# Moving the GLA norm's sum of squares from GpSimd into TensorE matmuls, and re-slotting the work around it, in a Mamba-2/GLA/MoE decoder step

## The chip, the cores and the metric

One core of one Trainium2 chip runs the whole program as one launch. The metric is device time in microseconds (us). Engines: TensorE (PE), VectorE (DVE), ScalarE (ACT), GpSimd (POOL), and SyncE (SP), whose queue issues nearly all DMAs. Each engine runs its own instruction list in order; they meet only at semaphores.

## What is computed

One decoder layer over 320 tokens (256 of a prompt, 64 of eight sampled sequences), float32, width 1024. After a norm and one wide input projection, a Mamba-2 (SSD) branch and a gated-linear-attention (GLA) branch run side by side; they are merged, and a mixture of experts follows. What the change touches is the norm of the GLA output and the start of the SSD branch:

```
z, xbc, dt, q, k, v, r, glr, ga, gb = split(h @ w_in)
xbc = silu(causal_conv(xbc))                  # xs, B, C of the SSD branch
o, gla_new = gla_chunked(q, k, v, lg, state)  # 4 heads x 256 values per token
o = rms_norm(o, gla_norm_w)                   # mean of squares over the 256 values of a head
o = o * silu(r)
cs = cumsum(dt * a);  decay = exp(cs_i - cs_j) masked;  cb = C_i . B_j
y = (cb * decay) @ (x * dt) + (C . state) * exp(cs)
```

## The kernel before

**Layout.** Features lie on the 128 partitions and the 320 tokens along the free dimension: `oF` holds the GLA output as 8 tiles of 128 x 320, two per head. Weights stream through `ring`, six slots of 1 MB, loaded by SP in a fixed order. One call of `proj(g)` (L827) multiplies one 128-column tile of a weight chunk with all 320 tokens: eight matmuls into `pjA` or `pjB`, and ACT's `evac(g)` copies the result out. PE may run ahead of `evac` by one tile. A float32 matmul shows as two records in the trace.

**The second stage** is a loop over 32 slots `s` that each engine writes out for itself, so that the slot number alone sets the order of work on an engine. In slot `s` PE does `proj(16 + s)`, then `ada` (L836, odd slots) or `ada_turn` (L846, even slots) for the conditioning vectors, then what is pinned to that slot: `dt_proj` at 20, `sums` at 22, the turned B matrices `b_turn(0..2)` at 24 to 26 (L1056, L1059, all three through PSUM `bank0`), the sums over partitions of the squared GLA output at 25 (L1117, against a matrix of ones, result in four banks `b[1]` to `b[4]`), and the first `cb` at 27 (L1071 to L1075, into `b[3]`). An odd slot's `ada` first waits for `s_mod`, which DVE raises in the even slots. ACT does `evac(16 + s)`, in odd slots `ada_copy` (L1585), at 12, 16, ... a Silu over four conv tiles (L1698), and here the square `osq` of `oF` (L1721) at 22, the copies `bT` of the turned B matrices (L1725) at 24 to 26, and the square root `rsg` (L1728) at 27. DVE does one tile of the causal convolution per slot (`conv(s - 9)`, five instructions from L2217 to L2224), the mean plus epsilon at 26 (L2287), `masked_cb(0)` at 28, then the reciprocals (L2295) and the scaling of `oF` (L2300) at 28 to 31, and at even slots the sum that raises `s_mod` (L2305). POOL adds the squares of a head's two tiles at 23 (L1980), so that PE sees one tile per head.

`conv(ct)` reads a double-buffered row; `evac` of a conv tile waits until the convolution two tiles back is done.

**The third stage** loops over 16 pairs of SSD heads `q`. PE: `proj`, `state_read(q)` (L1149, reads a state that SP loads by `ssd_in(q)`), two matmuls for the final state (L1166, L1167), then the output matmuls (L1176), which wait for `s_M`: both `masked(q)` products of DVE (L2336). DVE per pair: `scaled(q)` (L2316, x times dt from PSUM), `differences(q)` (L2327, six instructions), `masked(q)`, `outputs(q)`. ACT's `decays(q)` (L1743) stands between differences and masked. POOL follows `scaled` with three products (L2010 to L2014) and one of 1024 columns (L2019). `ssd_in(0)` and `ssd_in(1)` wait until the scaled `oF` is done, as does POOL's product with silu(r) at q = 1 (L2025).

Semaphore names used below: `s_osq` (squares), `s_oss` (their sums on PE), `s_onv` (DVE's steps of the norm), `s_osd` (square root), `s_btr`/`s_btc` (B turned/copied), `s_M` (masked).

Of the kernel before, what the change touches and what calls it, by code (L numbers as in the profile page):

```python
# [19 lines left out]
ALU = mybir.AluOpType  # L20
# [10 lines left out]
T = NP_ + NSAMP  # L31
# [5 lines left out]
GH, GDK, GDV = 4, 128, 256  # L37
# [5 lines left out]
EPS = 1e-6  # L43
# [106 lines left out]
def build(nc, d):  # L150

    ctx = ExitStack()
    with ctx:
# [184 lines left out]
        osq = regA[:, 0:KT * T].rearrange("p (k t) -> p k t", t=T)  # L338
        rsg = gF
# [12 lines left out]
        ones = cst[:, C_ONE:C_ONE + P]  # L352
# [67 lines left out]
        s_oc = sem("s_oc")  # L420
# [3 lines left out]
        s_gpfc = sem("s_gpfc")  # L424
# [186 lines left out]
        def _(sp):  # L611
# [20 lines left out]
            def ssd_in(q):  # L632
                if q >= 2:
                    sp.wait_ge(s_rd, GH + q - 1)
                    sp.wait_ge(s_sm, q - 1)
                else:
                    sp.wait_ge(s_onv, 16)
                    sp.wait_ge(s_gp, NL * GH)
                sp.dma_start(sn[:, q % 2], d["ss"][q]).then_inc(s_sin[q % 2], 16)

# [175 lines left out]
        def _(pe):  # L816
# [246 lines left out]
            def cb(g):  # L1063

                if g == 0:
                    pe.wait_ge(s_slu, 2)
                    pe.wait_ge(s_onv, GH)
                else:
                    pe.wait_ge(s_sa, 4 * g - 2)
                for c0, win in windows(bcFw, g):  # L1070
                    pe.matmul(b[3][c0:c0 + QUAD, NP_:T], win, bcF[:, 4 + g, NP_:T], start=True, stop=True,  # L1071
                              tile_position=(0, c0))
                for c0, c1, rows in TT[:2]:
                    pe.matmul(b[3][:, c0:c1], bcF[:, g, c0:c1], bcF[:, 4 + g, c0:c1], start=True, stop=True)
                pe.matmul(b[3][:, T:T + P], bcF[:, g, 0:P], bcF[:, 4 + g, P:2 * P],  # L1075
                          start=True, stop=True).then_inc(s_cb, 1)

            for s in range(N2):
                proj(16 + s)
                for hd in range(GH):  # L1080
                    if s == F_SLOT[hd] + 1:
                        gla_read(hd)
                    if s == F_SLOT[hd] + 2:
                        gla_prompt(hd)
                if s % 2:
                    pe.wait_ge(s_mod, 1 + s // 2)
                    ada(C_P2 + s, b[5])
                elif s:
                    ada_turn(7 + s // 2, b[5][:, 256:256 + 2 * NSEQ])
                for j in (2 * s, 2 * s + 1):  # L1090
                    if j < NL * GH:
                        level(j)
                for hd in range(GH):
                    if s == F_SLOT[hd]:
                        kd_turn(hd)
                    if s == F_SLOT[hd] + 1:
                        gla_o(hd)
                    if s == F_SLOT[hd] + 2:
                        gla_state(hd, 0)
                    if s == F_SLOT[hd] + 3:  # L1100
                        gla_state(hd, 1)
                if s == 20:
                    dt_proj()
                if s == 22:
                    sums()
                if 24 <= s < 27:
                    b_turn(s - 24)
                if s == 27:
                    cb(0)
                if s == 25:  # L1110

                    pe.wait_ge(s_osq, 3)
                    pe.wait_ge(s_csa, 4)
                    pe.wait_ge(s_dtv, 6)
                    pe.wait_ge(s_gpfc, GH)
                    for hd in range(GH):
                        pe.matmul(b[1 + hd][:, 0:T], ones, osq[:, 2 * hd, :], start=True, stop=True).then_inc(s_oss, 1)  # L1117

            ada_turn(23, b[5][:, 256:256 + 2 * NSEQ])

# [446 lines left out]
        def _(act):  # L1567
# [93 lines left out]
            for s in range(N2):  # L1661
# [44 lines left out]
                if s == 23:  # L1706
# [7 lines left out]
                    act.activation(csF[0:HEADS, :], b[2][0:HEADS, 0:T], ACT.Copy).then_inc(s_csa, 1)  # L1714
                    act.wait_ge(s_csa, 4)
                    act.dma_start(d["csd"], csF[0:HEADS, :]).then_inc(s_csd, 16)
                if s == 22:
                    act.wait_ge(s_oc, 2 * GH)
                    act.wait_ge(s_kdm, 2 * GH)
                    act.wait_ge(s_gp, NL * GH)  # L1720
                    act.activation(osq, oF[:, :, :], ACT.Square).then_inc(s_osq, 1)  # L1721
                if 24 <= s < 27:
                    t = s - 24
                    act.wait_ge(s_btr, t + 1)
                    act.activation(bT[:, t, :], b[0][:, :], ACT.Copy).then_inc(s_btc, 1)  # L1725
                if s == 27:
                    act.wait_ge(s_onv, 4)
                    act.activation(rsg, rsg, ACT.Sqrt).then_inc(s_osd, 1)  # L1728

# [202 lines left out]
        def _(pool):  # L1932
# [3 lines left out]
            for s in range(N2 + 1):  # L1936
# [31 lines left out]
                if 0 <= ct < NCONV:  # L1968
# [4 lines left out]
                    pool.tensor_copy(ncv[:, c, 0:3], row[:, S0 - 3:S0]).then_inc(s_ncv, 1)  # L1973
                    pool.tensor_copy(ncv[:, c, 3:27].rearrange("p (s t) -> p s t", t=3),
                                     row[:, S0:EXTW].rearrange("p (s t) -> p s t", t=SW)[:, :, SW - 3:SW]).then_inc(s_ncv, 1)
                if s == 23:
                    pool.wait_ge(s_osq, 1)
                    for j in range(2):
                        sq_ = osq[:, 4 * j:4 * j + 4, :].rearrange("p (h v) t -> p v h t", v=2)
                        pool.tensor_tensor(sq_[:, 0], sq_[:, 0], sq_[:, 1], ALU.add).then_inc(s_osq, 1)  # L1980
                if s == 22:
                    pool.wait_ge(s_dtv, 4)
                    pool.tensor_tensor(dtm, dta[:, 2:3, :].to_broadcast([P, NS, HEADS]),
# [2 lines left out]
            for q in range(PAIRS):  # L1986
# [33 lines left out]
                                   EB[:, :, hs].unsqueeze(3).to_broadcast([P, NS, 2, HD]), ALU.mult).then_inc(s_sm, 1)  # L2020
                if q == 1:

                    pool.wait_ge(s_onv, 16)
                    pool.wait_ge(s_sil, 1)
                    pool.tensor_tensor(oF[:, :, :], oF[:, :, :], rF[:, :, :], ALU.mult).then_inc(s_og, 1)  # L2025
            pool.wait_ge(s_dsp, DISPATCH_IDX)
# [46 lines left out]
        def _(dve):  # L2073
# [155 lines left out]
            for s in range(N2 + 1):  # L2229
# [49 lines left out]
                if s == 24:  # L2279
                    dve.wait_ge(s_gpf, GH)  # L2280
                    dve.wait_ge(s_gs, ROUNDS * GH)
                if s == 26:
                    for hd in range(GH):
                        dve.wait_ge(s_oss, hd + 1)
                        if hd == 0:
                            dve.wait_ge(s_kdx, 2 * GH)
                        on(dve.tensor_scalar(rsg[:, hd, :], b[1 + hd][:, 0:T], 1.0 / GDV, EPS, ALU.mult, ALU.add))  # L2287
                if s == 28:
                    masked_cb(dve, 0)

                if 28 <= s < 32:
                    if s == 28:
                        dve.wait_ge(s_osd, 1)
                    for hd in ((0, 1), (2,), (3,), ())[s - 28]:
                        on(dve.reciprocal(rsg[:, hd, :], rsg[:, hd, :]))  # L2295
                    for hd in ((), (0,), (1, 2), (3,))[s - 28]:
                        dve.wait_ge(s_onv, GH + ((2, 3, 6)[s - 29] if hd < 3 else 6))
                        for v in range(2):
                            o_ = oF[:, 2 * hd + v, :]
                            on(dve.scalar_tensor_tensor(o_, o_, vec[:, V_GN + v:V_GN + v + 1], rsg[:, hd, :],  # L2300
                                                        ALU.mult, ALU.mult))
# [55 lines left out]

            dve.wait_ge(s_ncv, 2 * NCONV)
            dve.wait_ge(s_pst, 16 * GH)
            scaled(0)  # L2360
            differences(0)
            for q in range(PAIRS):
                if q:
                    scaled(q)
                if q:
                    sample_states(q - 1)
                masked(q)
# [491 lines left out]
```

## Time and profile before

| quantity | value |
|---|---|
| three runs | 1030.09, 1033.33, 1033.46 us; median 1033.33 |
| the profiled execution | 1030.09 us, span 1028.1 us, mean granted TensorE clock 0.987 |
| busy: PE, DVE, ACT, POOL | 985.4, 385.5, 235.2, 139.8 us |
| second stage, slots 24 to 31 | from 295.3 to 341.2 us of the span |
| first pair of the third stage | from 342.2 to 351.7 us |

Times of rows are microseconds from the start of the span. A row of the timeline merges instructions of one line that follow each other: start, length, engine, line, operation, output and inputs, count, and in brackets the idle time of the engine before it and what ended that.

### The profile page before, as it was taken

How to read it: one execution, taken by the hardware profiler on the slowest of the kernel's cores; microseconds unless marked ns; L12 is line 12 of the kernel's file. 1: busy time of each engine (PE TensorE's matmuls, PEld its weight loads, DVE VectorE, ACT ScalarE, POOL GpSimd, SP SyncE). 2: the span in 40 equal slices, each digit the busy share in tenths (PEclk: the TensorE clock that was granted, in tenths of full speed). 3: DMA queues.
4: the chain of work that ended last, by engine and by line, in shares of the span. 5: the costliest groups of instructions: out<-in, count | busy, mean ns of one | idle time of the engine just before them, and what ended most of it. 6: DMA issues, size and time to landing. Idle time of an engine off the chain costs nothing.

```text
span 1028.1 us, 20300 instructions
## 1 busy us (share of the span) xinstructions
PE 985.4 (96%) x8539; PEld 745.2 (72%) x8539; DVE 385.5 (37%) x853; ACT 235.2 (23%) x467; POOL 139.8 (14%) x230
## 2 busy tenths in 40 slices
PE   5999999999999999999999999997899999999995
PEld 2667666666666666666666677665889999999981
DVE  3121234677257986656540611226110100101016
ACT  2240122233363322242251300002320111101013
POOL 0000132342020443224300000000100000000010
PEclk8999999999999999999999999998999999999998
DMA  9853344564355555646542633432839999999984
GB/s 378 318 213 121 125 164 144 193 231 174 136 201 202 217 208 198 234 156 227 185 143 85 255 123 123 164 117 77 313 140 385 398 410 400 416 386 420 395 335 131
DMA packets 47155, 237.62 MB, mean 231 GB/s; under 512 B 6800, under 2 KB 11248, under 8 KB 23792
## 3 DMA queue, kind: packets, MB, share of 16 engines
q1 hardware_dynamic: 45120, 230.85, 59.9%
q0 software_dynamic: 1520, 5.34, 1.5%
q8 instruction: 47, 0.77, 0.3%
q10 hardware_dynamic: 448, 0.50, 0.2%
q14 instruction: 20, 0.16, 0.0%
HBM read 212.31 MB, written 24.36 MB: 230 GB/s over the span
## 4 chain that ended last, share of the span: by engine, by line
PE 90%; DVE 4%; ACT 2%; DMA 1%; issue 1%; POOL 1%; DVEq 0%; SPq 0%; ACTq 0%; POOLq 0%
PE pjB L827 16%; PE pjA L827 15%; PE states L1364 11%; PE pjA L1212 7%; PE pjB L1212 7%; PE states L1367 5%; PE pjB L1364 3%; PE pjA L1364 3%; PE states L836 2%; PE pjA L1367 1%; PE pjB L1367 1%; PE bank L1176 1%; PE bank L951 1%; PE states L1191 1%; PE states L951 1%
## 5 line engine op out<-in xcount | busy, mean ns | idle before, releaser
L827 PE MATMUL pjB<-hF,ring 128*128 128x320 f32 x608 | 173.5, 439 | 0.0
L827 PE MATMUL pjA<-hF,ring 128*128 128x320 f32 x608 | 171.9, 436 | 0.5 <-ACT regA L1610 0.5
L1367 PE MATMUL states<-ring,oF 128*32 128x384 f32 x1392 | 154.6, 491 | 0.0
L1364 PE MATMUL states<-ring,oF 128*32 128x128 f32 x1392 | 154.4, 273 | 0.0
L1364 PEld LDWEIGHTS states<-ring,oF 128*32 128x32 f32 x1392 | 151.9, 110 | 0.2 <-issue 0.2
L827 PEld LDWEIGHTS pjB<-hF,ring 128*128 128x128 f32 x608 | 114.4, 192 | 49.2 <-issue 5.9
L827 PEld LDWEIGHTS pjA<-hF,ring 128*128 128x128 f32 x608 | 113.3, 190 | 50.5 <-issue 7.0
L2606 DVE TENSOR_TENSOR oF<-oF,states 128x384 f32<-128x384 f32 x15 | 8.3, 554 | 151.1 <-PE states L1367 151.1
L2336 DVE TENSOR_TENSOR G<-G 128x320 f32<-128x320 f32 x32 | 48.8, 1562 | 0.0
L1948 POOL TENSOR_TENSOR G<-regA,G 128x128 f32<-128x128 f32 (+1 forms) x32 | 19.0, 593 | 196.8 <-ACT G L1666 196.8
L1367 PE MATMUL pjB<-ring,hF 128*32 128x384 f32 x360 | 42.2, 493 | 0.0
L1364 PE MATMUL pjB<-ring,hF 128*32 128x128 f32 x360 | 42.1, 274 | 0.0
L1364 PEld LDWEIGHTS pjB<-ring,hF 128*32 128x32 f32 x360 | 38.2, 110 | 2.4 <-issue 2.4
L1367 PE MATMUL pjA<-ring,hF 128*32 128x384 f32 x336 | 39.2, 491 | 0.0
L1364 PE MATMUL pjA<-ring,hF 128*32 128x128 f32 x336 | 39.0, 273 | 0.0
L2039 POOL DMA_DIRECT2D yd<-hF x1 | 0.6, 637 | 265.6 <-DVE hF L2598 265.6
L1364 PEld LDWEIGHTS pjA<-ring,hF 128*32 128x32 f32 x336 | 36.7, 110 | 0.0
L1212 PE MATMUL pjA<-xsF,ring 128*128 128x320 f32 x128 | 35.9, 433 | 0.0
L1212 PE MATMUL pjB<-xsF,ring 128*128 128x320 f32 x128 | 35.8, 433 | 0.0
L1367 PEld LDWEIGHTS states<-ring,oF 128*32 128x32 f32 x1392 | 34.9, 108 | 0.0
L2019 POOL TENSOR_TENSOR G<-G,bp 128x1024 f32<-128x1024 f32 x16 | 34.5, 2159 | 0.0
L2030 POOL DMA_INDIRECT xd<-regA,idx x6 | 5.8, 974 | 207.9 <-DVE regA L2537 206.4
(508 smaller groups left out, 1418.8 us busy)
## 6 DMA issues: line engine op xcount, KB each, us to landing
ring<-in_w SPq DMA_DIRECT2D x171, 1024.0 KB, 8.1
G<-in_ss SPq DMA_DIRECT2D x16, 512.0 KB, 4.0
out_ss_new<-G SPq DMA_DIRECT2D x16, 512.0 KB, 2.7
G<-csd SPq DMA_DIRECT2D x16, 320.0 KB, 3.4
G<-in_sg SPq DMA_DIRECT2D x4, 1024.0 KB, 6.3
out_sg_new<-G SPq DMA_DIRECT2D x16, 256.0 KB, 2.9
yd<-hF SPq DMA_DIRECT2D x14, 288.0 KB, 6.4
rF<-in_w SPq DMA_DIRECT2D x2, 1024.0 KB, 9.9
```

What stands on the lines that cost most here:

```text
L827: mm = pe.matmul(pj[g % 2][:, 0:T], w[:, k, half * P:half * P + P], hF[:, k, :], start=(k == 0), stop=(k == KT - 1))
L836: mm = pe.matmul(out[q:q + QUAD, 0:256], scF[:, k, :], w[:, k, :], start=(k < 4), stop=(k >= 4), tile_position=(0, q), skip_group_check=True)
L951: mm = pe.matmul(bank[0:rows, c0:c1], left[:, c0:c1], right[:, c0:c1], start=True, stop=True)
L1176: pe.matmul(b[4][64 * j:64 * j + 64, c0:c1], x_[:, t, 64 * j:64 * j + 64], L[:, q % 2, j, c0:c1], start=True, stop=True)
L1191: mm = pe.matmul(upd[c][:, 0:2 * P], bT[rows, 2, g * P:g * P + P], xd[rows, 3:5, :].rearrange("p a c -> p (a c)"), start=True, stop=True, ...
L1212: mm = pe.matmul(pj[half][:, 0:T], w[:, k, half * P:half * P + P], src[:, k0 + k, :], start=(first and k == 0), stop=(last and k == KT - 1 ...
L1364: pe.matmul(bank[CAP:P, c * P:(c + 1) * P], rows(c, True), w[:, WIDE:512], start=first and c == 0, stop=last, tile_position=(0, CAP), skip ...
L1367: mm = pe.matmul(bank[QUAD * c:QUAD * c + QUAD, 0:WIDE], rows(c, False), w[:, 0:WIDE], start=first, stop=last, tile_position=(0, QUAD * c) ...
L1948: pool.tensor_tensor(ol, kl, el, ALU.mult)
L2019: pool.tensor_tensor(byhead(so[:, q % 2]), byhead(sn[:, q % 2]), EB[:, :, hs].unsqueeze(3).to_broadcast([P, NS, 2, HD]), ALU.mult).then_in ...
L2336: dve.tensor_tensor(L[:, q % 2, j, :], L[:, q % 2, j, :], cbm[:, g % 2, 0:T], ALU.mult).then_inc(s_M, 1)
L2606: dve.tensor_tensor(actE, sgE, b[3][:, 0:WIDE], ALU.mult).then_inc(s_eac, 1)
```

## The change

The squares are summed by PE itself: for each head two matmuls accumulate the two tiles of `osq`, and POOL's add is dropped. The sums are split over slots 25 and 26 and use only banks `b[1]` and `b[2]`, so that `cb(0)` no longer waits for the norm, while the second pair of heads waits until DVE has read the first. On ACT the square moves from slot 22 to 24, the three `bT` copies from slots 24 to 26 to slots 25 to 27, and the square root from 27 to 28. On DVE the four reciprocals become one over 1280 columns at slot 29, and the scaling stands at slots 30 and 31, two heads each. In the third stage `differences(0)` goes ahead of `scaled(0)`.

```diff
@@ sync: ssd_in
-                    sp.wait_ge(s_onv, 16)
+                    sp.wait_ge(s_onv, 13)
@@ tensor: cb
-                    pe.wait_ge(s_onv, GH)
+                    pe.wait_ge(s_oc, 2 * GH)
@@ tensor: slots
-                if s == 25:
-
-                    pe.wait_ge(s_osq, 3)
-                    pe.wait_ge(s_csa, 4)
-                    pe.wait_ge(s_dtv, 6)
-                    pe.wait_ge(s_gpfc, GH)
-                    for hd in range(GH):
-                        pe.matmul(b[1 + hd][:, 0:T], ones, osq[:, 2 * hd, :], start=True, stop=True).then_inc(s_oss, 1)
+                if s in (25, 26):
+
+                    pe.wait_ge(s_osq, 1)
+                    if s == 25:
+                        pe.wait_ge(s_csa, 4)
+                        pe.wait_ge(s_dtv, 6)
+                    else:
+                        pe.wait_ge(s_onv, 2)
+                    for j in range(2):
+                        hd = 2 * (s - 25) + j
+                        for v in range(2):
+                            mm = pe.matmul(b[1 + j][:, 0:T], ones, osq[:, 2 * hd + v, :],
+                                           start=(v == 0), stop=(v == 1))
+                        mm.then_inc(s_oss, 1)
@@ scalar: slots
-                if s == 22:
+                if s == 24:
                     act.wait_ge(s_oc, 2 * GH)
                     act.wait_ge(s_kdm, 2 * GH)
                     act.wait_ge(s_gp, NL * GH)
                     act.activation(osq, oF[:, :, :], ACT.Square).then_inc(s_osq, 1)
-                if 24 <= s < 27:
-                    t = s - 24
+                if 25 <= s < 28:
+                    t = s - 25
                     act.wait_ge(s_btr, t + 1)
                     act.activation(bT[:, t, :], b[0][:, :], ACT.Copy).then_inc(s_btc, 1)
-                if s == 27:
+                if s == 28:
                     act.wait_ge(s_onv, 4)
                     act.activation(rsg, rsg, ACT.Sqrt).then_inc(s_osd, 1)
@@ gpsimd: slots
-                if s == 23:
-                    pool.wait_ge(s_osq, 1)
-                    for j in range(2):
-                        sq_ = osq[:, 4 * j:4 * j + 4, :].rearrange("p (h v) t -> p v h t", v=2)
-                        pool.tensor_tensor(sq_[:, 0], sq_[:, 0], sq_[:, 1], ALU.add).then_inc(s_osq, 1)
@@ gpsimd: pair 1
-                    pool.wait_ge(s_onv, 16)
+                    pool.wait_ge(s_onv, 13)
@@ vector: slots
-                if s == 26:
-                    for hd in range(GH):
+                if s in (26, 27):
+                    for j in range(2):
+                        hd = 2 * (s - 26) + j
                         dve.wait_ge(s_oss, hd + 1)
                         if hd == 0:
                             dve.wait_ge(s_kdx, 2 * GH)
-                        on(dve.tensor_scalar(rsg[:, hd, :], b[1 + hd][:, 0:T], 1.0 / GDV, EPS, ALU.mult, ALU.add))
+                        on(dve.tensor_scalar(rsg[:, hd, :], b[1 + j][:, 0:T], 1.0 / GDV, EPS, ALU.mult, ALU.add))
@@
-                if 28 <= s < 32:
-                    if s == 28:
-                        dve.wait_ge(s_osd, 1)
-                    for hd in ((0, 1), (2,), (3,), ())[s - 28]:
-                        on(dve.reciprocal(rsg[:, hd, :], rsg[:, hd, :]))
-                    for hd in ((), (0,), (1, 2), (3,))[s - 28]:
-                        dve.wait_ge(s_onv, GH + ((2, 3, 6)[s - 29] if hd < 3 else 6))
+                if s == 29:
+                    dve.wait_ge(s_osd, 1)
+                    on(dve.reciprocal(rsg, rsg))
+                if s in (30, 31):
+                    on.wait()
+                    for hd in (2 * s - 60, 2 * s - 59):
                         for v in range(2):
                             o_ = oF[:, 2 * hd + v, :]
                             on(dve.scalar_tensor_tensor(o_, o_, vec[:, V_GN + v:V_GN + v + 1], rsg[:, hd, :],
@@ vector: third stage
-            scaled(0)
             differences(0)
             for q in range(PAIRS):
-                if q:
-                    scaled(q)
+                scaled(q)
                 if q:
                     sample_states(q - 1)
                 masked(q)
```

## Rows read from the trace of the kernel before

**Rows 1.** TensorE's waits, whole span: line <- releaser: total us, times, longest.

```profile
PE bank L1336 <- DVE regA L2537: 5.9, 1, 5.9
...
PE pjA L885 <- DVE hF L2130: 1.8, 1, 1.8
...
PE bank L1176 <- DVE G L2336: 0.8, 1, 0.8
```

**Rows 2.** The chain that ended last, 280 to 362 us: start, length, piece.

```profile
305.99 0.59 PE bank L1056 x4
306.57 1.62 PE states L1117 x6
...
308.73 4.31 PE pjA L827 x16
313.04 0.34 PE states L846 x4
...
320.87 4.31 PE pjA L827 x16
...
340.19 1.04 PE states L836 x16
...
349.48 0.77 PE bank L1176 x12
```

**Rows 3.** Timeline of ScalarE, 276 to 362 us.

```profile
286.80 2.34 ACT L1721 ACTIVATE regA<-oF 128x2560 f32<-128x2560 f32 x1
...
305.17 0.58 ACT L1725 ACTIVATE bp<-bank 128x512 f32<-128x512 f32 x1
305.65 0.38 ACT L1623 ACTIVATE G<-pjB 128x256 f32<-128x256 f32 x1
...
306.05 0.38 ACT L1585 ACTIVATE adaS<-states 128x256 f32<-128x256 f32 x1
...
321.66 1.27 ACT L1728 ACTIVATE G<-G 128x1280 f32<-128x1280 f32 x1
...
325.74 1.28 ACT L1698 ACT_TABLE_LOAD   x1
```

**Rows 4.** Timeline of VectorE, 276 to 362 us.

```profile
322.96 4.17 DVE L2295 RECIPROCAL G<-G 128x320 f32<-128x320 f32 x2 [0.43 <-ACT G L1728]
...
336.65 1.84 DVE L2300 SCALAR_TENSOR_TENSOR oF<-oF,vec,G 128x320 f32<-128x320 f32 x4
...
341.73 0.45 DVE L2217 TENSOR_SCALAR G<-G,vec 128x344 f32<-128x344 f32 x1
...
344.12 0.55 DVE L2316 TENSOR_TENSOR G<-bank,bp 128x384 f32<-128x384 f32 x1
...
346.26 3.07 DVE L2336 TENSOR_TENSOR G<-G 128x320 f32<-128x320 f32 x2
...
352.55 0.56 DVE L2316 TENSOR_TENSOR G<-bank,bp 128x384 f32<-128x384 f32 x1 [0.32 <-PE bank L1133]
...
354.15 3.04 DVE L2336 TENSOR_TENSOR G<-G 128x320 f32<-128x320 f32 x2
```

**Rows 5.** VectorE's groups by line, whole span: busy us, mean ns | idle before.

```profile
L2407 DVE RECIPROCAL G<-G 128x640 f32<-128x640 f32 x2 | 8.3, 4143 | 0.0
```

**Rows 6.** Instructions on tile G, VectorE: ns min/median/max, first and last start.

```profile
L2420 DVE TENSOR_TENSOR G<-G,rF x8: 491/492/493, 604.5 to 660.5; 128x320 f32<-128x320 f32 x8
```

**Rows 7.** Timeline of GpSimd, 276 to 362 us.

```profile
354.69 2.16 POOL L2019 TENSOR_TENSOR G<-G,bp 128x1024 f32<-128x1024 f32 x1
```

**Rows 8.** Windows: length, PE, PEld, DVE, ACT, POOL busy (x count), clock, DMA, GB/s.

```profile
18.00:19.00 1.00, 0.00 (x0) 0.00 (x0) 0.97 (x5) 0.60 (x1) 0.00 (x0) 0.51 0.99 410
...
714.00:715.00 1.00, 0.00 (x0) 0.00 (x0) 0.90 (x4) 0.00 (x0) 0.00 (x0) 0.67 0.00 0
724.00:725.00 1.00, 1.00 (x9) 1.00 (x8) 0.00 (x0) 0.59 (x1) 0.25 (x1) 0.71 0.84 254
```

**Rows 9.** The page's DMA issues: count, size of each, median us to landing.

```profile
G<-in_ss SPq DMA_DIRECT2D x16, 512.0 KB, 4.0
```

## The prediction

> **What bounds the kernel.** I read the table of busy times first: TensorE (PE) is busy 985 of 1028 us, so whatever delays PE inside the span delays the end. Then TensorE's waits, to see where it stands still at all: a few places, the longest behind the expert routing, and only 0.8 us in the region of the change, the first L1176 behind VectorE's `masked(0)` [rows 1]. The chain over 280 to 362 us confirms it: it runs PE, PE, PE, slot after slot, and leaves PE only just ahead of that L1176 [rows 2]. Then the timelines of ACT, DVE and POOL for the same stretch, because an engine that idles costs nothing until something is moved behind it. The reader is to see two things. PE has no slack in slots 24 to 31: each stall there is a loss, unless a later wait on DVE swallows it. And DVE, though only 37% busy overall, works almost without a pause from 322.96 to the end of `masked(0)` at 349.33 [rows 4], and PE has to wait for it. That stretch of DVE is a second bound, a hair longer than PE's own.
>
> **The change part by part.** I follow it in the order of time.
>
> *Slot 22/23: square and POOL's add leave.* The square took ACT 2.34 us at 286.80 [rows 3], with ACT idle behind it, and POOL's add was long done when PE used the sums at 306.57. Both are hidden, so their leaving gives nothing.
>
> *More matmuls.* Before, four matmuls of L1117 take PE from 306.57 to 308.73, 2.16 us, 0.54 each [rows 2]. After, eight: **+2.16 us** on PE. Nothing hides them, since PE runs its list in order and has no idle there.
>
> *The square at slot 24 and the copies a slot later.* `b_turn(1)` of PE is pinned to slot 25 and writes `bank0`, so it waits until ACT has copied `b_turn(0)`. Before, that copy started at 305.17, straight behind a Silu, and ended at 305.75; PE came to `b_turn(1)` at 305.99 [rows 2, 3]. It was just in time. After, ACT's list at this point reads: Silu, square, then in slot 25 `evac(41)`, `ada_copy`, and only then the copy. So the square starts at 305.17 and ends at 307.51; evac and ada_copy took 0.4 us from start to start and 0.38 for the last [rows 3], to 308.2; the copy takes 0.58, to 308.75. PE stands from 305.99 to 308.75: **+2.75 us**. Behind this wait on PE are queued the new matmuls and every later projection.
>
> *The same again at slot 26.* `b_turn(2)` waits for the copy of `b_turn(1)`, which ACT now does behind `evac(42)`, itself waiting for the end of the projection. The two pieces of evac and the copy need about 1.1 us from the projection's end (0.4, then 0.60 and the handover), PE's `ada_turn` covers 0.34 of it [rows 2]: **+0.75 us**. At slot 27 nothing on PE waits for the third copy. The wait for `s_onv` at slot 26 is met: DVE has read heads 0 and 1 by about 312, PE asks at about 318. `cb(0)` gains nothing, since before it did not wait.
>
> PE's sum up to the end of `proj(44)` (slot 28): 2.16 + 2.75 + 0.75 = 5.66. Before it ended at 325.18 [rows 2]; after at 330.84.
>
> *Square root at slot 28, one reciprocal at 29.* Now the DVE side is late as well. Before, the root was taken in slot 27, and DVE did two of the reciprocals from 322.96 to 327.1 while it would otherwise have waited for the next conv tile [rows 4]. After, ACT has in slot 28 evac, Silu, then the root. From the end of `proj(44)` to behind the evac it is 0.56 (325.18 to 325.74), then Silu 1.27, a table load 1.28, the root 1.27 [rows 3]: 330.84 + 4.4 = 335.2. The load ahead of the Silu falls away, since no root lies between it and the last Silu any more. The reciprocal: 320 columns cost about 2.09 in a row of two, 640 columns 4.14 [rows 4, 5], so 6.2 ns per column, and 1280 columns 8.1 us. One instruction in place of four saves about 0.4. DVE is through at 343.35.
>
> Here a rule can be weighed. In the trace the load at 325.74 takes 1.28 us and the activation in front of it had ended 0.02 before [rows 3]. The Trainium skill (ScalarE: Activation LUTs, "What ACT_TABLE_LOAD costs") adds a drain of about 1.38 to each switch. By it the root would come 1.4 later and the sum below grow by as much; by the row it does not, and I go by the row.
>
> *What is behind the reciprocal.* One conv tile costs 2.3 us (341.73 to 344.12 with a small sum of 0.1), four scalings 1.76 [rows 4]. So: conv(21) to 345.65, scaling of heads 0 and 1 to 347.4, the `s_mod` sum to 347.5. PE needs that sum for the `ada` of slot 31; it comes there at 345.85 (340.19 + 5.66 [rows 2]) and waits 1.7. I do not add this, because the next wait swallows it. DVE goes on: conv(22) to 349.8, scaling to 351.55, conv(23) and a sum to 353.95.
>
> *Third stage.* From `scaled(0)` to `masked(0)`'s start it was 344.12 to 346.26 [rows 4]: 0.47 for scaled, 1.67 for the differences. Turned round, differences end at 355.6. What follows `scaled` is POOL: for q = 1 the big POOL product started 2.14 after DVE's `scaled` (352.55 to 354.69) and ended at 356.85, and `masked(1)` ended at 357.19, 0.34 later [rows 4, 7]. DVE's masked takes 1.5 us per 320 columns there against 0.49 for the same shape where POOL is quiet [rows 6]. I read this as: the second product gets through only when POOL lets go. So `masked` ends 4.64 behind the start of `scaled`, if these follow each other directly. Before, for q = 0, it was 5.21 with the differences in between; after it is 1.67 + 4.64 = 6.31, so the turn costs **+1.1 us**. It gives ACT's `decays(0)` half a microsecond, which nobody needs. `masked(0)` ends at 355.6 + 4.64 = 360.25, L1176 starts 0.15 later at 360.4, against 349.48 [rows 2]. PE's earlier stall of 1.7 disappears in this.
>
> The Trainium skill says the same of this place (GPSIMD Engine Reference, "1. Specifications"): GpSimd's memory interfaces are shared with VectorE where the latter has two inputs in SBUF. `masked` has; `scaled` reads PSUM. It speaks against the turn, and the trace agrees with its 1.5 against 0.49.
>
> *Edits at no cost.* The states that `ssd_in(0)` fetches are now asked for at 351.6 and land 4.0 later [rows 9], about 355.6. PE, through its projection at about 354.7 (the end of `ada` at 348.6, `ada_turn` and `x_turn` with their handover 1.5, `proj` 4.5), arrives 1 us before them, but it would stand for DVE until 360.4 anyway; were DVE ahead, this would be the next gate. The weight loads queued behind it on SP are for tiles that PE reaches tens of microseconds later. POOL's product at q = 1 keeps its place.
>
> **Sum.** 360.4 − 349.48 = **+10.9 us**: 5.7 from PE's slots 25 and 26, 4.1 from reciprocals that no longer run in DVE's idle time, 1.1 from the turn. Behind this point nothing waits on clock time; weights are loaded as slots come free, PE waits for no DMA of weights later, and so the delay stays to the end.
>
> **The clock.** The profile shows what the chip does with a PE that stands. After PE idled 1.8 us [rows 1] behind very small matmuls the clock was at 0.51 in 18 to 19 us, the 1.2 GHz level. In the 5.9 us gap at 712.8 it went down inside 714 to 715 (mean 0.67) and came back inside 724 to 725 (0.71), so PE worked from 718.7 to 724.4 at half speed [rows 1, 8]: half of 5.7 is 2.9 us lost. The new gaps are 2.75 us at 306, and some 4.5 us before L1176 (354.7 to 360.4, broken by 1.2 us of small matmuls). Below, the bound is no drop at all (0), above two drops (5.8; the gap of slot 31 is swallowed). The first gap is longer than the pause at 17 to 19 us, but stands between dense projections, where the trace shows no gap of its kind; the second is nearer the 5.9 us one. I take one drop, **+2.9**.
>
> Likeliest: 10.9 + 2.9 = 13.8. Against the profiled execution, 1030.1, this gives 1043.9; that one was the fastest of three, and against the median, 1033.3, it would be 1047.1. I say 1045.
>
> **Rivals.**
> 1. *No drop of the clock*: +10.9, 1041 to 1044. For it: the gaps are short and stand between dense projections. Against: the 1.8 us pause.
> 2. *Two drops*: +16.7, 1047 to 1050. For it: the second gap is long. Against: after one drop PE works slower, which moves the phase of all that follows.
> 3. *VectorE does not become the bound*, only PE's terms count. PE alone would reach L1176 4.8 later than before (5.66 less the old wait of 0.8), giving 1034.9 against the profiled execution and 1038.1 against the median, within 0.5% of before. The one mechanism is the wide reciprocal: it decides if 1280 columns cost under about 2 us, not 8.1. The two widths in the trace say that the cost grows with the columns [rows 4, 5]. A gain beyond that has no source, since the change removes nothing from PE but a wait of 0.8 us.
> 4. *The stall of slot 25 is smaller*, because the square's place is not in front of the copy's or PE comes later than I think: without it and without any drop, +8, 1038 to 1041.
>
> **How the numbers follow.** Likeliest case (one drop) 0.42; no drop 0.25; two drops 0.18; rival 4, 0.09; rival 3, 0.06. Range: 1038.5, which takes in the case without a drop and part of rival 4, to 1050, two drops against the median. A measurement of this kernel can tell about 0.5%, 5.2 us, from no change. Slower by more: all but rival 3 and a part of 4, so 0.90; same 0.07; faster 0.03.
>
> **What would show it.** In the new profile: PE waits 2.8 us ahead of L1056's second group, for ACT, and under 1 us ahead of the third; L1117 (wherever it stands) has 16 records; the reciprocal is one instruction of 8.1 us that starts about 10 us behind the root's old place; PE waits about 2 us ahead of slot 31's L836 and some 4 to 5 us ahead of the first third-stage L1176, for DVE; POOL's products overlap `masked(0)`. The granted clock near 309 and 360 tells the number of drops. I am wrong if PE never stands at slot 25, if the reciprocal is much under 8 us, or if PE's waits for weights or for DVE before had slack that I did not see.

## The result: 1.5% slower

| | before | changed |
|---|---|---|
| median | 1032.01 us (4 runs, 1030.09 to 1033.46) | 1047.87 us (4 runs, 1046.04 to 1048.49) |
| profiled execution, span | 1030.09, 1028.1 us | 1046.16, 1044.0 us |
| ratio, 95% interval | | 1.0152 [1.0127, 1.0177] |

By the ratio that is 15.7 us more (the medians differ by 15.9): slower as forecast, inside the stated range, and 2.9 above the 1045 that was named. Run again beside other kernels (below, e8), the changed kernel gave 1.0149 [1.0123, 1.0175], with medians 14.0 us apart.

TensorE's waits in the profile after; beside the old ones [rows 1] five are new (columns as there):

```profile
PE bank L1342 <- DVE regA L2536: 5.9, 1, 5.9
PE bank L1364 <- DMA hF<-xd: 3.1, 1, 3.1
PE bank L1056 <- ACT bp L1731: 2.7, 1, 2.7
...
PE states L836 <- DVE mod L2306: 1.7, 1, 1.7
PE bank L1172 <- POOL G L2013: 1.4, 1, 1.4
...
PE bank L1059 <- ACT bp L1731: 0.7, 1, 0.7
...
PE states L1155 <- DMA G<-in_ss: 0.5, 1, 0.5
```

The waits of slots 25 and 26 are there at the forecast sizes, 2.7 and 0.7, and so is the one of slot 31, 1.7. The wait of the first output matmul on VectorE (0.8 before) is gone; instead PE waits 1.4 a little earlier, at the state matmul L1172, for POOL's second product of the pair. Its timeline in slots 25 and 26 and at the first pair:

```profile
306.93 1.11 PE L1056 MATMUL bank<-cst,bcF 128*128 128x128 f32 x4 [2.70 <-ACT bp L1731]
307.84 3.36 PE L1121 MATMUL states<-regA,cst 128*128 128x320 f32 x8
...
316.59 1.08 PE L1059 MATMUL bank<-cst,bcF 128*32 128x128 f32 x32 [0.73 <-ACT bp L1731]
317.60 2.42 PE L1121 MATMUL states<-regA,cst 128*128 128x320 f32 x8
...
326.14 4.47 PE L827 MATMUL pjA<-hF,ring 128*128 128x320 f32 x16
...
357.18 0.49 PE L1172 MATMUL bank<-G,bp 128*128 128x128 f32 x2 [1.42 <-POOL G L2013]
...
357.85 1.34 PE L1182 MATMUL bank<-G 128*64 128x128 f32 x12
```

The same eight records of L1121 take 3.36 us in slot 25 and 2.42 in slot 26, and the output matmuls (L1182) take 1.34 against 0.77 before [rows 2]. The windows give the reason; the number behind the last "(x..)" is the granted clock:

```profile
306.00:308.00 2.00, 1.07 (x5) 1.07 (x6) 1.73 (x4) 0.88 (x4) 0.50 (x2) 0.63 0.95 391
308.00:310.00 2.00, 2.00 (x6) 1.23 (x5) 0.56 (x2) 0.00 (x0) 0.21 (x1) 0.52 0.93 321
310.00:312.00 2.00, 2.00 (x9) 1.45 (x8) 0.98 (x2) 0.00 (x0) 0.00 (x0) 1.00 1.04 440
...
356.00:358.00 2.00, 0.82 (x6) 0.67 (x8) 2.00 (x5) 1.16 (x5) 2.00 (x4) 0.93 1.04 438
358.00:360.00 2.00, 2.00 (x16) 1.88 (x17) 2.00 (x3) 0.59 (x2) 1.57 (x1) 0.50 0.97 410
...
364.00:366.00 2.00, 2.00 (x7) 1.37 (x7) 2.00 (x3) 0.62 (x2) 2.00 (x4) 0.86 0.13 53
```

Two falls to the 1.2 GHz level, one behind each group of waits. VectorE and POOL, to be held against [rows 4, 7]:

```profile
334.92 8.15 DVE L2295 RECIPROCAL G<-G 128x1280 f32<-128x1280 f32 x1 [1.33 <-ACT G L1734]
...
353.70 1.33 DVE L2328 TENSOR_SCALAR G<-G,bp 128x128 f32<-128x128 f32 x6
354.94 0.55 DVE L2317 TENSOR_TENSOR G<-bank,bp 128x384 f32<-128x384 f32 x1
355.41 0.88 DVE L2337 TENSOR_TENSOR G<-G 128x320 f32<-128x320 f32 x2
356.21 3.79 DVE L2328 TENSOR_SCALAR G<-G,bp 128x128 f32<-128x128 f32 x6
```

```profile
355.63 1.14 POOL L2011 TENSOR_TENSOR G<-G,bp 128x256 f32<-128x256 f32 x1 [1.21 <-DVE G L2317]
...
357.66 1.91 POOL L2020 TENSOR_TENSOR G<-G,bp 128x1024 f32<-128x1024 f32 x1
```

The reciprocal is 8.15 us. `masked(0)` took 0.88 us for both products and ended 1.35 us behind the start of `scaled` (354.94 to 356.29), where 4.64 was forecast.

**Where the 15.9 us of span came from.** I compared the start times of the same PE instruction in both traces. At the prefix sums of slot 22 (L1036) the changed kernel was 1.75 us *ahead* (285.41 against 287.16); this was there already in the first 30 us, where the program is the same (a matmul of L885 stood at 26.07 against 27.81). At the first transpose behind the router it was 11.35 behind (730.03 against 718.68). So between these marks it lost 13.1 us. By the second expert (the second group of L1403 in the kernel before, at 764.35) it had lost 4.1 more, between there and the end 0.4 more. The stretch between the two marks, 431.52 us before, holds the whole change; below, "in the stretch" means its growth over that. It leaves out what differs before and behind it, but it is read from one execution of each kernel, and it too differs between executions, as e8 shows. The total time swings by 1 to 6 us over executions of one kernel.

### The profile page after: what moved, and what is told of

The parts are those of the page before. It is cut to its first block, busy times and chain, and to the rows that moved or that the text cites. A ratio compares the mean times of both kernels' runs of the same rounds, so it can differ in the third digit from the quotient of the medians.

```text
span 1044.0 us, 20310 instructions
## 1 busy us (share of the span) xinstructions
PE 994.8 (95%) x8547; PEld 750.8 (72%) x8547; DVE 386.0 (37%) x850; ACT 232.8 (22%) x466; POOL 138.0 (13%) x228
## 4 chain that ended last, share of the span: by engine, by line
PE 87%; DVE 4%; ACT 3%; issue 2%; DMA 1%; POOL 1%; ACTq 0%; DVEq 0%; SPq 0%; POOLq 0%
PE pjB L827 15%; PE pjA L827 14%; PE states L1370 11%; PE pjA L1218 7%; PE pjB L1218 7%; PE states L1373 6%; PE pjB L1370 3%; PE pjA L1370 3%; PE pjA L1373 1%; PE pjB L1373 1%; PE states L836 1%; PE bank L1182 1%; PE states L1197 1%; PE bank L951 1%; PE states L951 1%
## 5 line engine op out<-in xcount | busy, mean ns | idle before, releaser
L2337 DVE TENSOR_TENSOR G<-G 128x320 f32<-128x320 f32 x32 | 46.6, 1494 | 0.0
```

Source lines behind the costliest of these rows:

```text
L2337: dve.tensor_tensor(L[:, q % 2, j, :], L[:, q % 2, j, :], cbm[:, g % 2, 0:T], ALU.mult).then_inc(s_M, 1)
```

## The experiments

| kernel | ratio to before [95%] | in the stretch | router to second expert |
|---|---|---|---|
| changed | 1.0152 [1.0127, 1.0177] | +13.1 | +4.1 |
| e1 | 1.0039 [1.0025, 1.0054] | +2.6 | +3.2 |
| e2 | 1.0096 [1.0066, 1.0126] | +9.6 | +4.1 |
| e3 | 1.0000 [0.9986, 1.0015] | −0.9 | +4.6 |
| e4 | 1.0131 [1.0098, 1.0164] | +12.8 | +2.9 |
| e5 | 1.0074 [1.0048, 1.0099] | +5.1 | +0.2 |
| e6 | 1.0084 [1.0059, 1.0109] | +6.4 | +3.0 |
| e7 | 1.0068 [1.0043, 1.0093] | +8.3 | +2.0 |
| e8 | 1.0149 [1.0123, 1.0175] | +8.6 | +4.4 |
| e9 | 1.0089 [1.0069, 1.0108] | +11.4 | +0.2 |
| e10 | 1.0033 [1.0020, 1.0046] | +4.0 | +0.1 |
| e11 | 1.0002 [0.9992, 1.0013] | −0.9 | +4.3 |
| e12 | 1.0074 [1.0056, 1.0092] | +8.8 | +1.8 |

(The expectation of e8 counts that expert as the third.) The last column shows that the loss behind the router does not need the change: e3, as fast as before, has more of it than the changed kernel. The traces show what it is: how often the clock falls behind PE's wait for the gathered tokens. The first line is of the kernel before, the other two of the changed kernel:

```profile
732.00:734.00 2.00, 1.20 (x20) 1.22 (x24) 0.69 (x1) 1.88 (x2) 0.00 (x0) 1.00 0.99 360
744.00:746.00 2.00, 1.80 (x18) 1.57 (x22) 0.10 (x1) 1.29 (x2) 0.00 (x0) 0.50 0.99 393
762.00:764.00 2.00, 1.12 (x6) 1.05 (x6) 0.69 (x1) 0.60 (x1) 0.00 (x0) 0.50 0.00 0
```

There is no fall there in before, e5, e9 and e10 (up to 0.2 us), one in e1, e4, e6, e7 and e12 (1.8 to 3.2), and two in the changed kernel, e2, e3, e8 and e11 (4.1 to 4.6). The profile of before is one of the executions without a fall.

**e1: the eight matmuls alone.**

```diff
-                    pe.wait_ge(s_osq, 3)
+                    pe.wait_ge(s_osq, 1)
...
-                        pe.matmul(b[1 + hd][:, 0:T], ones, osq[:, 2 * hd, :], start=True, stop=True).then_inc(s_oss, 1)
+                        for v in range(2):
+                            mm = pe.matmul(b[1 + hd][:, 0:T], ones, osq[:, 2 * hd + v, :],
+                                           start=(v == 0), stop=(v == 1))
+                        mm.then_inc(s_oss, 1)
...
-                if s == 23:
-                    pool.wait_ge(s_osq, 1)
...
-                        pool.tensor_tensor(sq_[:, 0], sq_[:, 0], sq_[:, 1], ALU.add).then_inc(s_osq, 1)
```

> The kernel before with one part of the change: POOL's add is gone and TensorE sums with eight matmuls in slot 25 (four banks as before); ACT, the rest of DVE and the third stage as before. If PE is the bound in these slots, as the prediction has it, four more matmuls of 0.54 us cost +2.2 us, everything behind them simply later, the wait at the first L1176 still 0.8. If DVE's chain were the bound, the added PE time would be swallowed in that wait and the cost would be at most 1.4.

From slot 22 to the first state read of the third stage (L1149 before) it lost 2.15 us (from 0.61 ahead to 1.54 behind), as forecast. VectorE's wait in front of the output matmuls stayed, 1.0 us, and did not swallow it. In the total it is 4.0 us, with the interval from 2.6 to 5.6, more than the term; no run shows where the rest comes from in the median. The profile had one fall behind the router.

**e2: e1 and ACT's moves.**

```diff
-                if s == 22:
+                if s == 24:
                     act.wait_ge(s_oc, 2 * GH)
...
-                if 24 <= s < 27:
-                    t = s - 24
+                if 25 <= s < 28:
+                    t = s - 25
```

> As the one with eight matmuls, and ACT's square in slot 24 and its three B copies in slots 25 to 27; the root stays in slot 27, DVE as before. The prediction's terms give 2.2 for the matmuls, 2.75 and 0.75 for the two waits on ACT, 5.7 us together. If the pause of 2.7 us lets TensorE's clock fall, as the trace of the changed kernel has it (L1056 and L1121 at half speed, 1.5 us), it is 7.2. If instead the square's place costs nothing and the DVE part of the change is the whole loss, it is 2.2.

The waits are 2.7 and 0.7 again, and at slot 27 it had lost 7.1: the 5.66 of the sum and 1.5 of a clock at 0.63 and 0.52 in 306 to 310 us. Behind that it lost more than either expectation: the wait for `masked(0)` grew from 0.8 to 1.5 us, and a second fall behind it cost 1.9, together 9.6. The loss up to slot 27 is made by ACT's list and the added matmuls, not by VectorE's list, which is as before.

**e3: the turn alone.**

```diff
-            scaled(0)
             differences(0)
             for q in range(PAIRS):
-                if q:
-                    scaled(q)
+                scaled(q)
```

> The kernel before with differences(0) ahead of scaled(0) and nothing else. By the prediction's step (masked waits for POOL's big product) +1.1 us. By the trace of the changed kernel, where both masked products ran in 0.88 us because DVE got to them before POOL's work had started, it is the other way: the 0.8 us wait at the first L1176 goes, so -0.8 us, and POOL's first product is the one that is stretched.

It gained 0.9 us in the stretch; the times can't tell it from nothing. PE no longer waits at the first L1176. The prediction's step is refuted; `masked(0)` ends 1.77 us behind the start of `scaled`, not 4.64:

```profile
345.01 1.23 DVE L2327 TENSOR_SCALAR G<-G,bp 128x128 f32<-128x128 f32 x6
346.15 0.55 DVE L2316 TENSOR_TENSOR G<-bank,bp 128x384 f32<-128x384 f32 x1
346.62 1.30 DVE L2336 TENSOR_TENSOR G<-G 128x320 f32<-128x320 f32 x2
347.84 3.38 DVE L2327 TENSOR_SCALAR G<-G,bp 128x128 f32<-128x128 f32 x6
```

VectorE is through with `masked(0)` at 347.92, before POOL's big product begins at 348.71; the stretched instructions are the next pair's differences, which nobody awaits.

**e4: the changed kernel without the turn** (the diff of e3 reversed).

> The changed kernel with scaled(0) back ahead of differences(0). By the prediction's step 1.1 us faster than the changed one. By what its trace shows, slower: masked(0) would take 3.1 us again instead of 0.9 and the first third-stage output matmul would start near 359.0 instead of 357.85, +1.2 us.

In its first pair PE waits 2.7 us for `masked(0)` where the changed kernel waits 1.4 for POOL:

```profile
354.28 3.86 DVE L2328 TENSOR_SCALAR G<-G,bp 128x128 f32<-128x128 f32 x6
358.06 1.11 DVE L2337 TENSOR_TENSOR G<-G 128x320 f32<-128x320 f32 x2
```

```profile
359.31 1.33 PE L1182 MATMUL bank<-G 128*64 128x128 f32 x12 [2.72 <-DVE G L2337]
```

The expectation had `masked(0)` at 3.1 us; instead POOL's product falls on the differences, 3.86 for six against 1.33, and `masked` is quick. Which one it falls on does not matter here: both stand ahead of the output matmuls. The stretch is 12.8, no longer than the changed kernel's 13.1, because no clock fell in slot 25 in this execution. The clean comparison is with e8, below, which has no fall either up to the first output matmul: there e4 had lost 10.0 us since slot 22 and e8 8.6, so the turn saves the changed kernel 1.4, near the expected 1.2. The totals (1.0131 and 1.0152) do not resolve that.

**e5: the changed kernel with ACT's square and copies back** in slots 22 and 24 to 26 (e2's diff reversed).

> The changed kernel with ACT's square back in slot 22 and the three B copies back in slots 24 to 26; the split sums, the root at slot 28, the wide reciprocal and the turn stay. If the two waits on ACT in slots 25 and 26 are real PE losses, its PE is ahead of the changed kernel's by 3.5 us at slot 27, 5.0 with the clock's fall, and stays ahead: 5.0 us faster. If VectorE alone decided when the third stage starts, this would gain nothing.

1039.72 against 1046.95 for e8, 7.2 us faster where 5.0 was expected, and +5.1 in the stretch against 13.1 and 8.6. Against e8, where no clock fell in the stretch, that is 3.5, the size of the two waits on ACT, which are gone. Its clock fell behind the wait in slot 31 (0.50 in 348 to 350 us), and that fall was swallowed, because PE had to wait for POOL's second product anyway and still stood 0.43 us for it: at the first state read it had lost 5.5 since slot 22, at the output matmul 5.1.

**e6: everything but VectorE's part** (e2 and e3 together).

> The kernel before with eight matmuls in slot 25, ACT's square and copies moved, and the turn, but with the root in slot 27 and the reciprocals and scalings of VectorE as before. PE's terms 2.2 + 2.75 + 0.75, 1.5 for the clock, less 0.9 for the turn: +6.3 us against before up to the third stage, with no wait at the first L1176. The rest to the changed kernel, 13.1 in its trace, would be the VectorE part with its own fall of the clock, near 7. If the VectorE part were nothing, this kernel would be as slow as the changed one.

+6.4 in the stretch, with a fall in slot 25 and none later. To the changed kernel's 13.1 this leaves 6.7, near the expected 7; e7 shows 4.1 of it as VectorE's part, and the changed kernel's second fall is 3.0.

**e7: VectorE's part alone.**

```diff
-                if s == 27:
+                if s == 28:
                     act.wait_ge(s_onv, 4)
                     act.activation(rsg, rsg, ACT.Sqrt).then_inc(s_osd, 1)
```

and the change's own lines for one reciprocal at 29 and the scalings at 30 and 31.

> The kernel before with only the root in slot 28, one reciprocal over 1280 columns in slot 29 and the scalings in slots 30 and 31. The prediction's term: two reciprocals leave VectorE's idle time, +4.1 us at the first third-stage output matmul; a fall of the clock there, if the pause brings one, +2.9 more, so 4.1 to 7. If one wide instruction were much cheaper than four, it would be no change.

The output matmuls start 4.14 us later, counted from slot 22 (351.82 − 349.48, and it had been 1.80 ahead): the 4.1 of the prediction. Then the clock:

```profile
351.82 1.34 PE L1176 MATMUL bank<-G 128*64 128x128 f32 x12 [2.42 <-DVE G L2335]
...
357.04 6.49 PE L827 MATMUL pjB<-hF,ring 128*128 128x320 f32 x16
```

```profile
352.00:354.00 2.00, 2.00 (x17) 1.88 (x16) 0.78 (x5) 0.94 (x2) 0.00 (x0) 0.50 0.62 262
```

A projection of 6.49 us, where 4.57 is usual. By the next pair's state read the loss is 8.3, so this one fall cost 4.2. This kernel moves the root by a slot and joins the reciprocals at once, and no run separates the two. The rows speak for the root's place: one wide reciprocal takes 8.15 us where the separate ones took 4.17 + 2.15 + 2.15 = 8.47, so its width by itself saves 0.3.

**e8: the changed kernel again.**

> The changed kernel once more beside these. The part of its difference behind the third stage (about 4 us between the first router matmuls and the third expert) appeared in every kernel profiled so far except the one profile of before; if it is not of the change, the difference up to the router is again near 13 us and the medians differ by 13 to 15.

The expectation of 13 in the stretch missed, and tells the most: +8.6 only, with the clock at 1.00 in every window from 302 to 370 us. The waits are the same to 0.03 us; the last line is the window behind the first of them:

```profile
308.20 0.66 PE L1056 MATMUL bank<-cst,bcF 128*128 128x128 f32 x4 [2.70 <-ACT bp L1731]
308.69 2.32 PE L1121 MATMUL states<-regA,cst 128*128 128x320 f32 x8
...
356.98 0.49 PE L1172 MATMUL bank<-G,bp 128*128 128x128 f32 x2 [1.45 <-POOL G L2013]
357.30 0.39 PE L1173 MATMUL bank<-G,bp 128*128 128x128 f32 x2
357.62 0.77 PE L1182 MATMUL bank<-G 128*64 128x128 f32 x12
```

```profile
308.00:310.00 2.00, 1.80 (x9) 1.45 (x10) 1.78 (x5) 0.14 (x1) 0.12 (x1) 1.00 1.00 268
```

So the same waits in the same kernel let the clock fall or not, and the two falls are worth the difference: 1.5 in slot 25 and 3.0 at the first pair. The profiled execution took 1042.5, the lowest of five; the others reach 1048.4.

**e9, e12: more work in the waits.** Matmuls that nobody reads (0.54 us each) stand in the changed kernel's waits; five ahead of `b_turn(1)` in slot 25, three ahead of `ada` in slot 31, three ahead of L1172. e9 has the groups of slot 25 and of L1172, e12 all three.

```diff
+                if s == 31:
+                    pe.wait_ge(s_onv, 4)
+                    for _ in range(3):
+                        pe.matmul(b[2][:, 0:T], ones, bcF[:, 0, :], start=True, stop=True)
...
+                if s == 25:
+                    pe.wait_ge(s_csa, 4)
+                    for _ in range(5):
+                        pe.matmul(b[2][:, 0:T], ones, bcF[:, 0, :], start=True, stop=True)
...
+                if q == 0:
+                    for _ in range(3):
+                        pe.matmul(b[2][:, 0:T], ones, bcF[:, 0, :], start=True, stop=True)
```

> The changed kernel with eight idle matmuls more, whose results nobody reads: five of 0.54 us in slot 25 ahead of the wait for ACT, three ahead of the first third-stage state matmul. They stand in waits that are there anyway. If the clock's fall in these waits costs time, as two profiles of the changed kernel differ by 4.5 us up to the router with and without it, then this kernel with more work is faster than the changed one by up to 4.5 us, near 1043, and up to the router 8.6 us behind before. If the clock plays no part, it is as slow as the changed one or slower.

> The changed kernel with idle matmuls in all three of its new waits: five in slot 25, three in slot 31 ahead of ada, three ahead of the first third-stage state matmul. With only the first and the last filled, the clock fell behind the wait of 1.7 us in slot 31, the filling ran at half speed, and the kernel stood 11.4 us behind before at the router. If these waits alone let the clock fall, it now stays up through all of the stage and the kernel is 8.6 us behind before at the router, as the one changed profile without a fall, and its median a good 2 us under the 1042.1 of the other filling. If the fall comes from elsewhere, it is 11 again or more.

e9: 1042.11 us, about 5 less than the changed kernel, with eight matmuls more. Slot 25 held its clock. But the fall moved to the one wait left open, the 1.7 us of slot 31, and the next projection ran at half speed:

```profile
351.53 6.93 PE L827 MATMUL pjA<-hF,ring 128*128 128x320 f32 x16
...
358.96 1.88 PE L1176 MATMUL states<-bcF,cst 128*128 128x320 f32 x6
```

```profile
352.00:354.00 2.00, 2.00 (x5) 1.22 (x5) 1.89 (x4) 0.00 (x0) 0.00 (x0) 0.50 0.41 74
```

PE came to the last three filling matmuls at 358.96, when POOL's second product had been done for 1.2 us. There was no wait left to fill, and the three, at full speed again (1.88 us, as in e12), pushed the first pair back by their own length. The expectation of e12 says that they ran at half speed; the trace does not bear that out. So the stretch of e9 was 11.4, not 8.6: there the expectation missed. e12 has all three filled: the clock is 1.00 from 300 to 370 us, the stretch +8.8, and 1040.89 us, 6 below the changed kernel's 1046.95 but only 1.2 below e9, where 2 was expected. Its stretch is as long as that of e8, which had no filling and no fall. What its profile gains over that of e8 lies outside the stretch, most of it behind the router (1.8 against 4.4).

**e10: e7 with four such matmuls** ahead of the first output matmuls.

> The kernel with only the VectorE part of the change, and four idle matmuls (2.2 us) ahead of the first third-stage output matmul, in the wait of 2.4 us. Without them its profile had the clock at half for 9 us behind this wait and lost 4.2 us. If filling keeps the clock up, it is +4.1 us against before up to the router instead of 8.3; if not, 8.3 again.

+4.0 in the stretch against 8.3, and 1035.5 us against 1039.46; the slowest of its twelve executions is faster than the fastest of e7's four. The clock stayed at 1.00.

**e11: the kernel before with the turn, and filling in the dispatch of the experts** (nine matmuls in the 5.9 us wait [rows 1], three ahead of the wait for the gathered tokens).

> The kernel before with the turn (0.9 us of gain in its profile) and idle matmuls in the two long waits of the expert dispatch: nine (4.9 us) in the wait of 5.9 us ahead of the transposes, three (1.6 us) ahead of the wait for the gathered tokens. The profile of before works at half clock for 5.7 us there. If filling holds the clock up, 2.9 us are gained, with the turn 3.8 us against before, near 1029; a second fall after the token wait, seen in other profiles, may give more. If TensorE is not what limits the dispatch, it is 0.9 or nothing.

No gain: 1.0002. The filling did what it should; the first wait shrank to 0.9 and the transposes ran at full speed. But PE then waits for the tokens:

```profile
718.21 0.66 PE L1337 MATMUL bank<-cst,regA 128*128 128x128 f32 x4 [0.94 <-DVE regA L2538]
...
726.49 1.88 PE L1351 MATMUL states<-cst 128*128 128x320 f32 x6 [0.58 <-DVE G L2560]
730.55 0.63 PE L1361 MATMUL bank<-cst,hF 128*128 128x128 f32 x4 [2.18 <-DMA hF<-xd]
```

From the transposes to the tokens it is 12.3 us, as in the kernel before (718.68 to 730.91, 12.2). PE's speed does not set that time; the wait ends with the DMA of the tokens, and a faster PE only waits longer. Behind it the clock fell twice, 4.3 us in the table.

## Why the prediction held, and where not

**More matmuls, +2.16: right.** e1 shows 2.15. **The two waits on ACT, 2.75 and 0.75: right**, 2.70 and 0.73 in every kernel that has them (the changed one, e2, e4, e6, e8), gone in e5. **The missing table load: right.** ACT's Silu follows the evac directly (331.03), then a load of 1.28, then the root. The load begins 0.02 behind the end of the Silu (332.30, 332.32), so the row's price held. The drain that the Trainium skill adds (ScalarE: Activation LUTs, "What ACT_TABLE_LOAD costs") did not show here:

```profile
331.03 1.27 ACT L1704 ACTIVATE xsF<-xsF 128x1280 f32<-128x1280 f32 x1
332.32 1.28 ACT L1734 ACT_TABLE_LOAD   x1
333.62 1.27 ACT L1734 ACTIVATE G<-G 128x1280 f32<-128x1280 f32 x1
```

**VectorE's part, +4.1: right.** e7 shows 4.14, with the 8.15 us reciprocal and a wait in slot 31 that the next wait swallows.

**The turn, +1.1: wrong in sign.** The step said that the second masked product gets through only when POOL lets go, and that `masked` ends 4.64 behind `scaled`. That distance came from q = 1, where `sample_states` stands between the two, so POOL's big product was already running when `masked` came. Here VectorE goes from `scaled` straight to `masked` and is through 1.35 us (e3: 1.77) behind the start of `scaled`, ahead of that product. The contention is real, but what pays is the instruction that meets POOL's long one, and the turn moves it from `masked` to the next pair's differences. Measured: −0.9 (e3), −1.4 in the changed kernel (e4 and e8). The gate of the first pair is then POOL's second product, and the states of `ssd_in(0)` are late by 0.5. The prediction had hidden that behind a wait for VectorE; it is hidden behind the wait for POOL. The contention is also what the Trainium skill states (GPSIMD Engine Reference, "1. Specifications"): memory interfaces shared with VectorE. That this speaks against the turn was my inference, and the measurement is against it.

**Sum without the clock: 10.9 forecast, 8.6 measured** (e8; 8.8 in e12). The turn accounts for the difference: 1.1 forecast against −1.4 is 2.5, and the sums differ by 2.3.

**The clock, one fall of 2.9: neither the number nor the size was met.** The profile after had two falls, 1.5 and 3.0; e8 had none; e7's single one cost 4.2. That the stretch came to 13.1 against 13.8 forecast is partly luck: the sum without the clock was 2.3 too high and the clock 1.6 too low. Rival 1, no fall, is what e8's profile shows, with 8.6 where 10.9 stood; rival 2, two falls, is the profile after, with 13.1 where 16.7 stood.

That the falls come with the waits is shown by filling them. The filled kernels do more work and are faster: e9 and e12 than the changed kernel, with intervals clear of its own, and e10 than e7. The mean granted clock of the span, known for every execution, agrees: 0.984 to 0.989 in the six of e12, 0.977 to 0.984 in those of the changed kernel. How much of the 6 us between e12 and the changed kernel belongs to the falls in the stretch is not shown, because the number of falls behind the router differs as well. For the same reason it stays open what makes the medians 15.9 and 14.0 us apart where the sum had 13.8.

**What stays open.** Why equal waits sometimes bring a fall and sometimes not, in the stretch and behind the router. Rival 3 (no bound on VectorE) is refuted by e7, rival 4 (a smaller stall in slot 25) by the 2.70 in every trace that has ACT's moves and no filling. The prediction named its gate in the first pair wrongly: PE stood 0.5 and 1.4 us there, for the states and for POOL, not 4.5 for VectorE's `masked`.

## What to carry to other kernels

Where one engine is full, walk the other engines' instruction lists slot by slot: work moved ahead of a small copy that the full engine awaits costs its whole length, although both engines have idle time on average. An instruction placed in an engine's idle time is free only there: two of the reciprocals ran in VectorE's idle time, and a root one slot later took that away (4.1 us). That several short ones fill such a gap better than one wide one is likely but was not tested by itself. And price a new pause on TensorE at more than its length: a few idle matmuls in an unavoidable wait are a cheap way to see, and sometimes to save, what the clock takes behind it.

## What was not expected of the hardware

Behind pauses of 1.7 to 2.7 us between float32 matmuls that otherwise ran without a gap the clock went to half (e2, e5, e7, e9), though not always (e4 and e8 in slot 25). The kernel with eleven idle matmuls more (e12) was 0.6% faster than the same kernel without. And a VectorE instruction that meets a long POOL product is stretched by it, also one with a single tensor input: six `TENSOR_SCALAR` took 1.2 to 1.3 us free and 3.4 to 3.9 beside the 1.9 us product.
